# A stick-breaking attention and convolution layer on eight cores: the order of TensorE's and ScalarE's work in the attention stage taken from a plan of five queues, z in two groups, two larger rings

### What does this kernel compute?

```
h = layer_norm(x) @ w_in            # x: 16 x 2048 x 1024, h split into nine parts of 1024
q, k, v, z_sb, c_val, c_gate, z_cv, g_sb, g_cv = split(h)
# attention, 16 heads of 64, blocks of 128 queries, strictly causal (s < t):
#   A[t, s] = sigmoid(l_ts) * prod over s < j < t of (1 - sigmoid(l_tj)),  l = q.k / 8
o_sb = A @ v
y_sb = (o_sb * silu(z_sb)) @ w_sb_proj
u    = silu(layer_norm(causal_depthwise_conv31(c_val * sigmoid(c_gate)) + conv_b))
y_cv = (u * silu(z_cv)) @ w_cv_proj
merged = sigmoid(g_sb) * y_sb + sigmoid(g_cv) * y_cv
out  = layer_norm(2**0.25 * layer_norm(x) + merged @ w_out)
```

### What was edited?

`slot_tiles` and `super_slots` are gone. A class `Flow` keeps a running time for each of TensorE, ScalarE, VectorE, GpSimd and the transposing DMAs of SyncE, with fixed durations; `plan_order` steps through the stage once, before the kernel is built, and at each step takes a piece of logits, a product (with a margin of 1 us) or a projection tile, whichever can start first; a piece is put ahead of a tile when the scans would have less than 3 us of work in hand. The result `FOLLOW` lists what comes after each piece; TensorE and ScalarE both follow it. `GATE_AT` gives the place of each gate on GpSimd, now also between the two heads of a slot. The z tiles of a chunk come as two groups of two, with q between them. The ring of scan results (`PIXCAP`) grows from 10240 to 12288 elements of 4 bytes, that of the weights (`WBCAP`) from 6144 to 8192 of 2 bytes; together 12 KB per partition, taken from the DMA scratch, which is now set to 4096. `*_DEP` is renamed `*_PAST`.

```diff
 NXT, NT1, NHB, NST = 5, 4, 3, 5
 FXT = 8
-PIXCAP = 10240
+PIXCAP = 12288
 WTCAP = 13312
 NPV = 4
-LAG_PV = 3
-PV_KEYS = 2400
-WBCAP = 6144
+WBCAP = 8192
 MERGE_KEYS = 512
 NWT = 8
...
 BG_HEAD = 7
-Z_SLOT = 1
+SCRATCH = 4096
+NPJ = 2
+NEVER = 1e9
+DMA_RATE = 125e3
+V_MARGIN = 1.0
+SLACK = 3.0
 
 
...
+class Flow:
+
+
+    def __init__(self):
+        self.pe = self.act = self.dve = self.pool = self.sp = self.dma = 0.0
+        self.silu = False
+        self.lg, self.pj, self.pv_free = [0.0, 0.0], [0.0] * NPJ, 0.0
+        self.npiece = self.ntile = 0
+        self.sig, self.scan, self.sub, self.land = {}, {}, {}, {}
+        self.pv, self.pvc, self.gate, self.acc = {}, {}, {}, {}
+        self.ev = {(k, 0, t): 0.0 for k in "qk" for t in range(4)}
+        self.subs, self.moves, self.gates, self.gate_at = [], [], [], {}
+        self.coming = (0, 0)
+
+    def run_act(self, ready, took, silu=None):
+        t = max(self.act, ready)
+        if silu is not None and silu != self.silu:
+            self.silu = silu
+            t += 1.4
+        self.act = t + took
+        return self.act
+
...
+    def run_product(self, u):
+        self.pe = max(self.pe, self.product_ready(u) + 0.1) + 0.1 + 0.118 * (NB - SLOTS[2 * u][1])
+        self.pv[u] = self.pe
+        self.pvc[u] = self.pv_free = self.run_act(max(self.pe + 0.15, self.gate.get(u - NPV, 0.0)), 0.39)
+        self.gates.append(u)
+        if not self.subs:
+            self.run_gate(self.coming)
+        self.settle()
+
...
+    def run_tile(self, unit):
+        self.pe = max(self.pe, self.pj[self.ntile % NPJ] + 0.05) + 2.0
+        silu = {"z": True, "sg": False, "pg": False}.get(unit[0])
+        self.pj[self.ntile % NPJ] = self.ev[unit] = self.run_act(self.pe + 0.15, 0.6, silu)
+        self.acc[unit] = self.pe
+        self.ntile += 1
+
+
+def chunk_tiles(c):
+    nb = BG_HEAD * c
+    bg = BG[nb:] if c + 1 == NCH else BG[nb:nb + BG_HEAD]
+    q, k = [[[(kind, c + 1, t)] for t in range(4) if c + 1 < NCH] for kind in "qk"]
+    z = [[("z", c, t), ("z", c, t + 1)] for t in (0, 2)]
+    return [[b] for b in bg[:2]] + z[:1] + q + z[1:] + k + [[b] for b in bg[2:]]
+
+
+def plan_order():
+
+    f = Flow()
+    follow = {}
+    units = []
+    n = p = u = 0
+    at = None
+    while n < NSL or u < NSUP or units:
+        ready = []
+        if n < NSL and f.piece_ready(n, p) < NEVER:
+            ready.append((max(f.piece_ready(n, p), f.pe), 0))
+        if u < NSUP and f.product_ready(u) < NEVER:
+            ready.append((max(f.product_ready(u) + V_MARGIN, f.pe), 1))
+        if units and f.tile_ready(units[0][0]) < NEVER:
+            ready.append((max(f.tile_ready(units[0][0]), f.pe), 2))
+        t, what = min(ready)
+        if what == 2 and n < NSL:
+            lag = f.piece_ready(n, p) - f.pe
+            if lag < 0.7 * 2.0 * len(units[0]) and f.dve - f.pe - lag < SLACK:
+                what = 0
+        if what == 0:
+            f.run_piece(n, p)
+            at = (n, p)
+            follow[at] = []
+            if (n % NB, p) == (0, 0):
+                units += chunk_tiles(n // NB)
+            n, p = (n, p + 1) if p + 1 < pieces_of(n) else (n + 1, 0)
+        elif what == 1:
+            f.run_product(u)
+            follow[at].append(("pv", u))
+            u += 1
+        else:
+            for unit in units.pop(0):
+                f.run_tile(unit)
+                follow[at].append(unit)
+    return follow, f.gate_at
+
+
...
-    nc = bass.Bass("TRN2", target_bir_lowering=False)
+    nc = bass.Bass("TRN2", target_bir_lowering=False, dynamic_dma_scratch_size=SCRATCH)
...
@@ GpSimd
-                def pool_gate(n):
-                    for u in SUPER.get(n, []):
+                def pool_gate(place):
+                    for u in (u for u in range(NSUP) if GATE_AT[u] == place):
...
                     for hh in range(2):
+                        pool_gate((n, hh))
                         e.wait_ge(s_scan, 2 * g + hh + 1)
...
-                    pool_gate(n)
...
@@ TensorE (ScalarE runs through the same list)
                     for p_ in range(pieces_of(n)):
...
-                            for p, kind, tc, t4 in TILES[n]:
-                                if p == p_:
...
-                    for u in SUPER.get(n, []):
...
+                        for unit in FOLLOW[n, p_]:
+                            if unit[0] == "pv":
+                                pe_product(unit[1])
+                                continue
+                            kind, tc, t4 = unit
...
```

More of the change, by code:

```diff
@@ L77, in ring @@
 def ring(sizes, cap):
-    off, dep = [], []
+    off, past = [], []
     def places(i):
@@ L96, in ring @@
         off.append(best[2])
-        dep.append(best[1] if best[1] >= 0 else None)
-    return off, dep
-PIX_OFF, PIX_DEP = ring([2 * (slot_len(n) + 2) for n in range(NSL)], PIXCAP)
+        past.append(best[1] if best[1] >= 0 else None)
+    return off, past
+PIX_OFF, PIX_PAST = ring([2 * (slot_len(n) + 2) for n in range(NSL)], PIXCAP)
 MERGED = [slot_len(n) <= MERGE_KEYS for n in range(NSL)]
 WB_ITEM = [(n, hh) for n in range(NSL) for hh in ((0,) if MERGED[n] else (0, 1))]
-WB_OFF, WB_DEP = ring([slot_len(n) * (2 if MERGED[n] else 1) for n, hh in WB_ITEM], WBCAP)
+WB_OFF, WB_PAST = ring([slot_len(n) * (2 if MERGED[n] else 1) for n, hh in WB_ITEM], WBCAP)
 WB_AT = {it: i for i, it in enumerate(WB_ITEM)}
@@ L107 @@
 WT_SIZE = [slot_len(2 * u) * (4 if MERGED[2 * u] else 2) for u, hh in WT_ITEM]
-WT_OFF, WT_DEP = ring(WT_SIZE, WTCAP)
+WT_OFF, WT_PAST = ring(WT_SIZE, WTCAP)
 WT_AT = {it: i for i, it in enumerate(WT_ITEM)}
[L112 to L141, removed]
@@ L144, with run_gate, settle, piece_ready @@
-TILES = slot_tiles()
+class Flow:
[16 more added lines that the diff above has]
+        return self.act
+    def run_gate(self, before):
+        u = self.gates.pop(0)
+        self.pool = max(self.pool, self.pvc[u] + 0.1) + 0.67
+        self.gate[u] = self.pool
+        self.gate_at[u] = before
+    def settle(self):
+        while True:
+            moved = False
+            if self.subs:
+                n, h = self.subs[0]
+                past = WB_PAST[WB_AT[n, 0 if MERGED[n] else h]]
+                if past is None or WB_ITEM[past] in self.land:
+                    r = max(self.scan[n, h], 0.0 if past is None else self.land[WB_ITEM[past]]) + 0.1
+                    while self.gates and self.pvc[self.gates[0]] + 0.4 <= max(self.pool, r):
+                        self.run_gate((n, h))
+                    self.pool = max(self.pool + (0.1 if h == 0 else 0.0), r) + 0.185 + 0.00166 * slot_len(n)
+                    self.sub[n, h] = self.pool
+                    self.subs.pop(0)
+                    self.coming = None if (n, h) == (NSL - 1, 1) else (n + h, 1 - h)
+                    if not MERGED[n]:
+                        self.moves.append((n, h))
+                    elif h:
+                        self.moves.append((n, 0))
+                    moved = True
+                elif self.gates:
+                    self.run_gate((n, h))
+                    moved = True
+            if self.moves:
+                n, h = self.moves[0]
+                past = WT_PAST[WT_AT[n // 2, h]]
+                if past is None or WT_ITEM[past][0] in self.pv:
+                    r = max(self.sub[n, 1 if MERGED[n] else h] + 0.15, 0.0 if past is None else self.pv[WT_ITEM[past][0]] + 0.1, self.sp)
+                    self.sp = r + 0.3
+                    took = slot_len(n) * 256 * (2 if MERGED[n] else 1) / DMA_RATE
+                    self.dma = max(self.dma, r) + took
+                    self.land[n, h] = self.dma + 2.0
+                    self.moves.pop(0)
+                    moved = True
+            if not moved:
+                return
+    def piece_ready(self, n, p):
+        c, qb = SLOTS[n]
+        past = PIX_PAST[n]
+        if ("q", c, qb // 4) not in self.ev or ("k", c, 3) not in self.ev or (past is not None and (past, 1) not in self.sub):
+            return NEVER
+        r = max(self.lg[self.npiece % 2], self.ev["q", c, qb // 4], self.ev["k", c, 3])
+        return r if past is None else max(r, self.sub[past, 1] - 0.2)
+    def run_piece(self, n, p):
+        m = min(512, slot_len(n) - 512 * p)
+        self.pe = max(self.pe, self.piece_ready(n, p) + 0.05) + 0.04 + m / 2133.0 + (0.25 if p == 0 else 0.0)
+        past = PIX_PAST[n]
+        e = self.run_act(max(self.pe + 0.15, 0.0 if past is None else self.sub[past, 1] + 0.1), 0.18 + 0.00166 * m, False)
+        self.lg[self.npiece % 2] = e
+        self.npiece += 1
+        if p + 1 == pieces_of(n):
+            for h in range(2):
+                self.dve = max(self.dve, e + 0.1) + 0.05 + 0.00209 * slot_len(n)
+                self.scan[n, h] = self.dve
+                self.subs.append((n, h))
+            self.settle()
+    def product_ready(self, u):
+        c, qb = SLOTS[2 * u]
+        need = [(2 * u + i, h) for i in range(2) for h in ((0,) if MERGED[2 * u + i] else (0, 1))]
```

(146 more changed lines are left out.)

74 lines of the change are left out of this document (10 added, 64 removed).

### Where does the old version spend its time?

The page is one execution under the profiler, slowest core; times in us unless marked ns, Lnnn a source line. Parts: engine busy times, 40 slices in busy tenths (PEclk is TensorE's granted clock), DMA queues, the critical chain, the costliest instruction groups (busy, mean ns, idle before and its releaser), DMA issues.

```text
span 2520.9 us, 40342 instructions; the slowest of 8 cores (2482.3 to 2520.9 us)
## 1 busy us (share of the span) xinstructions
PE 2010.0 (80%) x11912; PEld 929.1 (37%) x11912; DVE 1873.3 (74%) x1336; ACT 1210.7 (48%) x1719; POOL 1796.2 (71%) x1335
## 2 busy tenths in 40 slices
PE   5977777767767898889939777778677869979896
PEld 3433333333333343334414333333333334434342
DVE  5488888888889455548874789998899865545588
ACT  3565555645655233622236656656465633345122
POOL 4368888888888377747844589887888764675576
PEclk9988889989898999999969889898889889989998
DMA  8468998897799464685573479766787763334763
GB/s 177 73 111 147 153 154 139 154 161 132 144 152 179 85 127 98 120 204 158 160 208 71 99 138 173 151 134 135 150 150 135 148 126 109 81 79 102 214 191 112
DMA packets 726771, 348.88 MB, mean 138 GB/s; under 512 B 641025, under 2 KB 673793, under 8 KB 726560
## 3 DMA queue, kind: packets, MB, share of 16 engines
q1 hardware_dynamic: 607520, 250.81, 47.3%
q0 software_dynamic: 74880, 37.75, 12.4%
q10 hardware_dynamic: 44160, 57.74, 7.6%
HBM read 170.05 MB, written 71.30 MB: 96 GB/s over the span
## 4 chain that ended last, share of the span: by engine, by line
PE 52%; DMA 13%; issue 9%; DVE 9%; ACT 6%; POOL 5%; SPq 4%; ACTq 1%; DVEq 0%; POOLq 0%
PE po L680 22%; DMA R<-U 8%; PE lg L680 7%; DVE U L1139 6%; PE po L720 4%; PE po L786 4%; ACT U L974 4%; PE po L855 4%; POOL U L614 3%; PE lg L879 3%; SPq L503 3%; PE lg L750 3%; PE lg L816 2%; PE po L816 2%; DMA U<-gates 2%
## 5 line engine op out<-in xcount | busy, mean ns | idle before, releaser
L1139 DVE TENSOR_TENSOR_SCAN U<-U,po 128x1536 f32<-128x1536 f32 (+15 forms) x512 | 1188.8, 2398 | 192.5 <-ACT U L974 192.4
L614 POOL TENSOR_TENSOR U<-U 128x1536 bf16<-128x1536 f32 (+15 forms) x512 | 1017.3, 1999 | 225.6 <-DVE U L1139 180.9
L974 ACT ACTIVATE U<-lg 128x1024 f32<-128x1024 f32 (+3 forms) x640 | 545.0, 899 | 39.8 <-PE lg L756 19.9
L680 PE MATMUL po<-hT,wsA 128*128 128x512 bf16 x2176 | 539.6, 401 | 10.7 <-ACT U L942 6.9
L786 PE MATMUL po<-R 128*64 128x256 bf16 (+1 forms) x2304 | 176.4, 308 | 202.5 <-DMA R<-U 188.9
L750 PE MATMUL lg<-U 64*128 64x512 bf16 (+3 forms) x1280 | 222.6, 373 | 143.9 <-ACT U L974 141.4
L680 PEld LDWEIGHTS po<-hT,wsA 128*128 128x128 bf16 x2176 | 208.5, 102 | 282.8 <-issue 78.2
L680 PE MATMUL po<-hT,U 128*128 128x512 bf16 x1024 | 275.9, 422 | 0.0
L786 PEld LDWEIGHTS po<-R 128*64 128x64 bf16 x2304 | 145.8, 126 | 230.1 <-issue 228.3
L680 PE MATMUL lg<-hT,wsA 128*128 128x512 bf16 x896 | 202.1, 384 | 8.2 <-POOL U L619 6.0
L666 POOL TENSOR_TENSOR hT<-U 128x512 bf16<-128x512 f32 x64 | 107.8, 1684 | 105.3 <-DVE U L1196 94.7
(11 more groups left out here) (109 smaller groups left out, 2376.0 us busy)
## 6 DMA issues: line engine op xcount, KB each, us to landing
U<-x SPq DMA_DIRECT2D x64, 512.0 KB, 7.7
U<-gates SPq DMA_DIRECT2D x64, 512.0 KB, 4.4
gates<-sg ACTq DMA_DIRECT2D x64, 256.0 KB, 3.4
gates<-R ACTq DMA_DIRECT2D x64, 256.0 KB, 3.3
y<-U SPq DMA_DIRECT2D x32, 512.0 KB, 5.7
wsA<-w_in POOLq DMA_DIRECT2D x48, 256.0 KB, 6.9
w_cast<-wsA ACTq DMA_DIRECT2D x48, 256.0 KB, 3.9
wsA<-w_cast ACTq DMA_DIRECT2D x44, 256.0 KB, 2.8
```

What stands on the lines that cost most here:

```text
L614: e.tensor_tensor(out=dst, in0=src[0], in1=src[1], op=ALU.subtract).then_inc(s_sub, 1)
L680: ins = e.matmul(out=acc, lhsT=wt[:, kc, :], rhs=rhs3[:, kc, t4 * 512:(t4 + 1) * 512], start=(kc == 0), stop=(kc == NCH - 1))
L974: e.activation(out=PiX[n][:, :, 1 + p_ * 512: 1 + p_ * 512 + m], in_=lg[nqk % 2][:, :].rearrange("p (h k) -> p h k", h=2)[:, :, 0:m], func ...
L1139: e.tensor_tensor_scan(out=PiX[n][:, hh, 1:L + 1], data0=PiX[n][:, hh, 1:L + 1], data1=zb, initial=1.0, op0=ALU.mult, op1=ALU.max).then_in ...
```

### What were the times without the change?

| | before |
|---|---|
| time, median of 3 (lowest to highest) | 2523.97 us (2522.76 to 2525.99) |
| the profiled execution: its time, its span | 2522.43 us, 2520.9 us |
| spans of the eight cores | 2482.3 to 2520.9 us |
| busy share of the span: TensorE, VectorE, GpSimd, ScalarE | 80%, 74%, 71%, 48% |
| granted TensorE clock, mean | 0.907 |
| attention stages, about | 160 to 840 us and 1410 to 2080 us |

### What did the forecast say?

VectorE's scans were taken to bound the attention stages, with 146.6 us of idle to win. Net 80 - 10 - 10 = 60 us, so 2523.97 - 60 = 2464 us, range 2425 to 2512 us.

### What happened to the run time?

Faster: a run takes 5.3% less time than it did.

The ratio to before is 0.9468 with a 95% interval of 0.9426 to 0.9511: the kernel is 5.3% faster, about 134 us. Two of its four executions, 2387.53 and 2396.08 us, belong to this ratio; in the other two (2467.28 and 2558.45 us) the cores of one or both dies ran at a lower granted clock, which is why the plain median, 2431.68 us, lies higher than the ratio says.

What follows compares the result with a forecast made beforehand.

Steps and rivals of the forecast that it cites:

- The bound: Attention stages: VectorE's scans set the pace; all that can be won is their 146.6 us of idle.
- The share won: Attention stages: a little over half the scans' idle returns, about 45 of 83.6 and 35 of 63.0 us, together 80 us.
- The rings: Ahead of the scans in attention: larger rings let the sigmoids run further ahead; no size of its own.
- Two more table loads per chunk: ScalarE, 16 chunks: 2.56 us more each, 41 us in all; it has slack, so a quarter is charged, 10 us.
- Denser DMA: DMA engines, 0.88 to 0.98 busy in stretches of the first sequence: denser scans meet later transposes, 10 us lost.
- The other side: Fixed times miss DMA landings, products block, split z stalls sigmoids twice; 2 us at each of 16 chunks, 2556 us; slower 0.10.
- the two charges: Losses set against the 80 us gain: 10 us for added ScalarE table loads, 10 us for later-landing transposes.

### Why was the prediction wrong: right cause, too little of it won?

The main cause of the gain is that VectorE's scans, which set the pace of both attention stages, no longer run dry: their wait for ScalarE's sigmoids fell from 192.4 to 49.8 us (142.6 us) on the slowest core, and from 181.9 to 48.1 us (133.8 us) in the mean of the eight cores, for a time about 134 us shorter (ratio 0.9468). It took the planned order and the deeper ring of scan results together: the larger rings alone left the time at 1.002 of before, the plan alone at 0.986.

- **The bound.** It was said that the scans set the pace and that all to be won was their idle time, 146.6 us inside the two stages. Right: scan busy time stayed (1188.8 and 1184.5 us), the attention windows, first to last scan, shrank by 146.9 us, and the idle between the first and last scan was 192.4 less 41.9 us for the two starts, 150.5 us.
- **The share won.** It was said that a little over half comes back, 80 us. This is the step that failed: the mechanism was right and the size was not. All but some 8 us of the 150.5 came back; in the second sequence VectorE was busy 591.76 of 591.80 us. Half was a guess with no row behind it. The holes were of two kinds: 80.8 us in 16 holes behind the block of four z tiles, one a chunk, and 69.7 us elsewhere, such as behind a product that stood for its transpose. With the plan for both and the deeper ring each kind vanished almost whole. With only the tiles put back to their old places the kernel took 0.966 of before, and 43.3 us of holes stood behind the z block and 4.6 us elsewhere; with only the products put back it took 0.967, with 7.5 us behind the block and 59.6 us elsewhere. The waits for transposes at a product, 188.9 us before, were 75.9 us after and 222.4 us with the old products.
- **The rings.** They were named only as a help, with no term. Alone they brought nothing (1.002), yet the plan without them brought only 1.4% (0.986), with the sigmoids waiting 156.4 us for their ring and the scans 153.5 us. Both together brought 5.3%. The two parts do not add: order was the first limit and the depth of the ring of scan results the next one right behind it. With the weight ring alone put back the kernel still stood at 0.951, so the ring of scan results makes most of this step; that is argued by what is left over, as it was not put back by itself.
- **Two more table loads per chunk.** It was said that a quarter of their 41 us on ScalarE would be lost, 10 us. Charged too high: inside the two stages of the change the scans stand still for 7.8 us in all, whatever the cause, so what the loads cost them is at most that. With z in one group, and 32 loads of 1.28 us fewer, the kernel stood at 0.948, the change at 0.947. That run shows the sum of two things, the split and its loads, and the sum is nothing that can be measured; so the split, which had been named as a source of gain, brought no more than its loads cost, as far as the times can tell. The Trainium skill, ScalarE: Activation LUTs, section "What ACT_TABLE_LOAD costs", gives 1283 ns for the load and about 1380 ns for a drain with it; the trace agrees on the load (1283 ns) and shows no drain between it and the eviction of z on either side: a load at 509.77 us ended at 511.05 and the eviction of z began at 511.06 us, that ended at 512.15 and the load back began at 512.17 us.
- **Denser DMA.** It was said that scans which run denser would meet transposes that land later, 10 us. Charged too high as well: the 7.8 us are all that is left for both charges together. The DMA share of the first attention stage rose from 0.88 to 1.05. There the transposes landed after 4.3 us at the median, 4.2 before; the slowest took 18.2 us, 12.4 before. Of the 75.9 us that TensorE still stood at products for them hardly any reached the scans.
- **The other side.** The fear was that fixed durations miss the real landings and that products block in long slots too. The plan does miss some: a product still waited 9.1 us once, until 488.4 us. But the sigmoids were far enough ahead: the scans ran without a gap from 136.3 to 506.2 us, across that wait.

Without the two charges and with the 142.6 us in place of 80, the sum gives 2523.97 - 142.6 = 2381 us; the two fast executions took 2387.53 and 2396.08 us. The windows outside the stages lost 3.5, 6.5 and 1.7 us again on the slowest core. The middle one (from the last scan of one sequence to the first of the next) grew on the other cores too, from 578.8 to 584.4 us in the mean of the eight; the cause stays open.

### What carries over to other kernels?

Where one engine should never stop, count its idle time between its first and last instruction, sort it by what the feeding engine was doing, and ask of each kind whether the change takes away its cause; where it does, price the whole kind: here 142.6 of 150.5 us came back, and half was a guess. An order fixed ahead and the depth of the buffer in front of the bound engine were worth little one by one here (1.4% and nothing, 5.3% together): test both together before throwing away either. A product that waits at the head of an in-order queue costs nothing as long as its wait is shorter than the work already in the buffer, like the 9.1 us wait here. And a profile of the slowest core alone can mislead by some microseconds: the 142.6 us that core shows are 133.8 us in the mean of the eight.

### What did the runs show of the hardware that was not expected?

- The mean busy share of the DMA engines came out above 1 in stretches (1.09 between 280 and 360 us of the kernel after, 1.05 over its first attention stage) with 169 to 174 GB/s moved, and in that stage the transposes landed at the median as before (4.3 us, 4.2 before).
- The DMA scratch set to 4096 showed no cost in the time: GpSimd's weight loads took 919 ns to issue with it and 918 without, in the kernel with only rings and scratch changed, whose ratio was 1.002 (0.997 to 1.007). The 1 MB weight loads at the head of a sequence landed after 21.7 us at the median there, 19.6 before; what made the difference was not tested. The Trainium skill, SBUF — State Buffer, section "SBUF size: 192, 224, or 256?", counts 16 KiB per partition for this scratch; here the kernel ran with 4096 and had the 12 KB for its rings.
